# Feed-forward and down weights read in runs of four adjoining rows per DMA engine

### What is the reference?

```python
# D_MODEL = 2048, D_FF = 5632
x = x + rmsnorm(mix, norm_mix_post[l])

h = rmsnorm(x, norm_ffn_pre[l])
f = (jax.nn.silu(h @ w_gate[l]) * (h @ w_up[l])) @ w_down[l]
x = x + rmsnorm(f, norm_ffn_post[l])
```

### What was edited?

The two transfers of a wide unit from the feed-forward on no longer take the even and the odd rows. The 128 rows are seen as 16 runs of 8, one for each DMA engine; the first transfer takes the first four rows of each run, the second the last four. Partitions are as before: the first transfer fills the even ones, the second the odd ones. So partition 8e + 2r + q now holds channel 8e + 4q + r of its block. `h_row` and `hidden` are written with their columns in that order, by two VectorE instructions where there was one, and the gain `ffn_g` is loaded once more in that order. The last 512 rows of down, which come in narrow units, keep their order, as do all units before the feed-forward.

```diff
+DEALT = 2
+PD = P // DEALT
+ENGINES = 16
+ER = PD // ENGINES
...
             for q in range(2 if wide else 1):
                 slot = (turn + q) % SLOTS
-                lap[slot] += 1
+                if wide and n >= AT_FFN[0]:
+                    lap[slot] += 1
+                    transfers.append((n, slice(q, P, DEALT), slice(q * ER, (q + 1) * ER), slot, 16 * lap[slot]))
+                else:
+                    lap[slot] += 1
+                    rows = slice(q, P, 2) if wide else slice(0, P)
+                    transfers.append((n, rows, rows, slot, 16 * lap[slot]))
                 parts.append((slot, 16 * lap[slot]))
-                transfers.append((n, slice(q, P, 2) if wide else slice(0, P), *parts[-1]))
...
+        def source(n, rows):
+
+            src = stream[n][0]
+            if stream[n][1] <= STEP or n < AT_FFN[0]:
+                return src[rows, :]
+            return src.rearrange("(e s) c -> e s c", e=ENGINES)[:, rows, :]
...
-                sp.dma_start(ring[rows, at:at + size], src[rows, :]).then_inc(part_loaded[slot], 16)
+                sp.dma_start(ring[rows, at:at + size], source(n, src_rows)).then_inc(part_loaded[slot], 16)
...
+            for i in range(DEALT):
+                act.dma_start(ffn_g[slice(i, P, DEALT), :],
+                              params[:, PAT["ffn_g"]:PAT["ffn_g"] + KC]
+                              .rearrange("(e s) c -> e s c", e=ENGINES)[:, i * ER:(i + 1) * ER, :]).then_inc(ffn_g_loaded, 16)
...
+            def blocks(rows, q):
+
+                return rows.rearrange("p (b e q r) -> p b q e r", q=DEALT, r=ER, e=ENGINES)[:, :, q]
+
+            def dealt(rows, q):
+
+                return rows.rearrange("p (b e r q) -> p b q e r", q=DEALT, r=ER, e=ENGINES)[:, :, q]
...
-            dve.tensor_scalar(h_row[:, :], x_res[:, :], inv, None, ALU.mult).then_inc(h_scaled, 1)
+            for q in range(DEALT):
+                dve.tensor_scalar(dealt(h_row[:, :], q), blocks(x_res[:, :], q), inv, None, ALU.mult).then_inc(h_scaled, 1)
...
-                dve.tensor_tensor(hidden[:, i % 2, 0:width], ps[:, pass_banks(i)[1], 0:width], silu_gate[:, i % 2, 0:width],
-                                  ALU.mult).then_inc(hid_made, 1)
+                whole = width - P if i == len(PASSES) - 1 else width
+                for q in range(DEALT):
+                    dve.tensor_tensor(dealt(hidden[:, i % 2, 0:whole], q), blocks(ps[:, pass_banks(i)[1], 0:whole], q),
+                                      blocks(silu_gate[:, i % 2, 0:whole], q), ALU.mult).then_inc(hid_made, 1)
+                if whole < width:
+                    dve.tensor_tensor(hidden[:, i % 2, whole:width], ps[:, pass_banks(i)[1], whole:width],
+                                      silu_gate[:, i % 2, whole:width], ALU.mult).then_inc(hid_made, 1)
```

More of the change, by code:

```diff
@@ L159, in build @@
         skip = keep("skip", [P, HEADS, OWN])
+        ffn_g = keep("ffn_g", [P, KC])
         stat = keep("stat", [P, 36])
@@ L200, in build @@
         own_made, own_taken = sem("own_made"), sem("own_taken")
+        ffn_g_loaded = sem("ffn_g_loaded")
         post_loaded, post_spread, post_taken, stored = (sem("post_loaded"), sem("post_spread"), sem("post_taken"),
@@ L316, in _ @@
             sp.dma_start(dt_cols[:, :, :], w_dt).then_inc(dtw_loaded, 16)
-            for t, (n, rows, slot, landed) in enumerate(transfers):
+            for t, (n, rows, src_rows, slot, landed) in enumerate(transfers):
                 src, size = stream[n]
@@ L320, in _ @@
                 if t >= FLIGHT:
-                    _, _, earlier_slot, earlier_landed = transfers[must_have_landed(t)]
+                    _, _, _, earlier_slot, earlier_landed = transfers[must_have_landed(t)]
                     sp.wait_ge(part_loaded[earlier_slot], earlier_landed)
@@ L517, in _ @@
                 if i >= 2:
-                    act.wait_ge(hid_made, i - 1)
+                    act.wait_ge(hid_made, DEALT * (i - 1))
                 act.activation(silu_gate[:, i % 2, 0:width], ps[:, pass_banks(i)[0], 0:width], ACT.Silu).then_inc(gate_silu, 1)
@@ L727, in _ @@
             inv = inverse(1)
-            dve.tensor_scalar(h_row[:, :], x_res[:, :], inv, None, ALU.mult).then_inc(h_scaled, 1)
+            for q in range(DEALT):
+                dve.tensor_scalar(dealt(h_row[:, :], q), blocks(x_res[:, :], q), inv, None, ALU.mult).then_inc(h_scaled, 1)
             dve.wait_ge(h_turned, 1)
+            dve.wait_ge(ffn_g_loaded, 16 * DEALT)
             dve.tensor_tensor(h_t[:, :, :].rearrange("p (j c) t -> p c j t", j=TILES),
                               ps[:, HT_BANK, :].rearrange("p (c j t) -> p c j t", j=TILES, t=OWN),
-                              pcol("ffn_g", 0, KC).rearrange("p (j c) -> p c j", j=TILES).unsqueeze(3)
+                              ffn_g[:, :].rearrange("p (j c) -> p c j", j=TILES).unsqueeze(3)
                               .to_broadcast([P, KC // TILES, TILES, OWN]), ALU.mult).then_inc(h_ready, 1)
@@ L982, in _ @@
             join_sums(1)
-            pe.wait_ge(h_scaled, 1)
+            pe.wait_ge(h_scaled, DEALT)
             for b in range(RW // P):
@@ L993, in hid_turn @@
                 _, width = PASSES[i]
-                pe.wait_ge(hid_made, i + 1)
+                pe.wait_ge(hid_made, DEALT * (i + 1) + (i == len(PASSES) - 1))
                 if i >= 2:
@@ L1003, in _ @@
                 if i >= 2:
-                    pe.wait_ge(hid_made, i - 1)
+                    pe.wait_ge(hid_made, DEALT * (i - 1))
                 for n in range(KC // ku):
```

### Where does the old version spend its time?

The page is one execution under the profiler, slowest core; times in us unless marked ns, Lnnn a source line. Parts: engine busy times, 40 slices in busy tenths (PEclk is TensorE's granted clock), DMA queues, the critical chain, the costliest instruction groups (busy, mean ns, idle before and its releaser), DMA issues.

```text
span 599.3 us, 5697 instructions; the slowest of 8 cores (596.4 to 599.3 us)
## 1 busy us (share of the span) xinstructions
PE 363.9 (61%) x2553; PEld 183.1 (31%) x2553; DVE 65.5 (11%) x124; ACT 53.6 (9%) x108; POOL 6.1 (1%) x26
## 2 busy tenths in 40 slices
PE   2999999999965534454355434446456443553346
PEld 2867568487621101111011101112112222221123
DVE  2241010377300100000000000000000000000001
ACT  3242010221420200000000000000000100000000
POOL 3000000000000000000000000000000000000000
PEclk9999999999977776776767776786776677677768
DMA  8999999999999999999999999999999999999994
GB/s 236 339 325 332 337 334 339 340 336 355 338 343 342 346 346 344 324 352 349 337 350 343 338 348 337 336 344 349 344 341 346 344 348 347 328 344 336 348 315 182
DMA packets 10431, 200.22 MB, mean 334 GB/s; under 512 B 1700, under 2 KB 1956, under 8 KB 2344
## 3 DMA queue, kind: packets, MB, share of 16 engines
q1 hardware_dynamic: 10256, 199.63, 97.8%
q10 hardware_dynamic: 152, 0.24, 0.2%
HBM read 199.60 MB, written 0.26 MB: 333 GB/s over the span
## 4 chain that ended last, share of the span: by engine, by line
DMA 78%; PE 21%; DVE 0%; ACT 0%; issue 0%; DVEq 0%; SPq 0%; ACTq 0%
DMA ring<-in_w_ffn 45%; DMA ring<-in_w_down 20%; PE ps L833 12%; DMA ring<-in_w_out 8%; PE ps L811 5%; DMA ring<-in_w_last 2%; PE ps L775 2%; DMA x_rows<-in_x_win 1%; PE ps L821 1%; DMA ring<-in_w_end 1%; PE ps L785 0%; PE ps L887 0%; DVE xs_t L533 0%; ACT x_t L398 0%; PE ps L848 0%
## 5 line engine op out<-in xcount | busy, mean ns | idle before, releaser
L1011 PE MATMUL ps<-ring,h_t 128*32 128x512 f32 (+1 forms) x768 | 128.7, 837 | 134.0 <-DMA ring<-in_w_ffn 134.0
L1011 PEld LDWEIGHTS ps<-ring,h_t 128*32 128x32 f32 x768 | 35.0, 155 | 225.8 <-issue 224.5
L943 PE MATMUL ps<-ring,hid_t 128*32 128x256 f32 x704 | 61.7, 522 | 67.2 <-DMA ring<-in_w_down 65.3
L833 PE MATMUL ps<-x_t,ring 128*128 128x256 f32 x384 | 84.6, 380 | 0.0
L833 PEld LDWEIGHTS ps<-x_t,ring 128*128 128x128 f32 x384 | 72.6, 190 | 12.5 <-issue 2.9
L943 PEld LDWEIGHTS ps<-ring,hid_t 128*32 128x32 f32 x704 | 31.2, 148 | 97.3 <-issue 89.8
L740 DVE TENSOR_TENSOR hidden<-ps,silu_gate 128x512 f32<-128x512 f32 (+1 forms) x3 | 1.9, 648 | 261.9 <-PE ps L1011 261.9
L811 PE MATMUL ps<-ring,x_t 128*64 128x512 f32 x128 | 28.3, 595 | 0.0
L519 ACT ACTIVATE silu_gate<-ps 128x512 f32<-128x512 f32 (+1 forms) x3 | 1.7, 561 | 240.6 <-PE ps L1011 240.6
L943 PE MATMUL ps<-ring,y_t 128*32 128x512 f32 x64 | 11.0, 850 | 13.2 <-DMA ring<-in_w_out 13.2
L775 PE MATMUL ps<-turn_by,x_rows 128*128 128x128 f32 x64 | 10.1, 336 | 11.0 <-DVE turn_by L543 11.0
(11 more groups left out here) (157 smaller groups left out, 140.2 us busy)
## 6 DMA issues: line engine op xcount, KB each, us to landing
ring<-in_w_ffn SPq DMA_DIRECT2D x32, 2048.0 KB, 24.6
ring<-in_w_down SPq DMA_DIRECT2D x20, 2048.0 KB, 24.5
ring<-in_w_ffn SPq DMA_DIRECT2D x16, 1536.0 KB, 18.2
ring<-in_w_glu SPq DMA_DIRECT2D x8, 2048.0 KB, 19.3
ring<-in_w_out SPq DMA_DIRECT2D x8, 2048.0 KB, 24.4
ring<-in_w_blocks SPq DMA_DIRECT2D x6, 2048.0 KB, 18.8
ring<-in_w_z SPq DMA_DIRECT2D x4, 2048.0 KB, 18.7
ring<-in_w_c SPq DMA_DIRECT2D x2, 2048.0 KB, 18.8
```

Source lines behind the costliest of these rows:

```text
L833: last = pe.matmul(ps[:, block_bank(m), 0:WIN], w[:, b, k, :], x_t[:, k, :], start=(k == 0), stop=(k == KC - 1))
L943: last = pe.matmul(tile(bank, j)[:, 0:width], chunk, w[:, i, j, b, :], start=(first and i == 0), stop=(final and i == len(chunks) - 1))
L1011: last = pe.matmul(tile(pass_banks(i)[g], j)[:, 0:width], h_t[:, k, :], w[:, g, j, :], start=(k == 0), stop=(k == KC - 1))
```

### How long did it take before?

| | before |
|---|---|
| time, median of 3 runs | 615.11 us (602.23 to 615.49) |
| profiled execution, time | 601.05 us |
| its span on core 4 | 599.3 us (596.4 to 599.3 over the cores) |
| TensorE matmul busy | 363.9 us, 61% |
| VectorE (DVE) busy | 65.5 us, 11% |
| DMA traffic | 200.22 MB, mean 334 GB/s |
| chain that ended last | DMA 78%, TensorE 21% |

### Faster or slower?

Slower: a run takes 36.5% more time than it did.

| | before | after |
|---|---|---|
| time, median of 8 runs each | 601.25 us | 820.89 us |
| range | 599.42 to 615.49 | 816.22 to 826.54 |
| ratio, 95% interval | | 1.3652 [1.3613, 1.3692] |
| profiled execution | 601.05 us | 816.22 us |
| span of its slowest core | 599.3 us | 814.5 us |

The kernel became slower by more than a third. (The three runs before with a median of 615.11 us are among the eight; five more lay between 599.42 and 601.76 us.) These are lines of the page after: the span, the rate in 40 equal slices, the chain that ended last, and the transfers (count, KB each, median us from issue to landing).

The account below looks back on a forecast made before the run. The weight stream bounds the kernel: 134.2 MB of wide units take 390 us at 344 GB/s, and the rate was expected to stay. So no change was forecast: 602 us, beside 602.23 us before, range 591 to 616 us.

Parts of the forecast that it names:

- That the stream of weights bounds the kernel: From 220 to 575 us the DMA engines are fully busy at 340 to 344 GB/s; only another rate changes the time.
- That the work on chip does not matter: At the turn into the feed-forward, extra DVE pieces and small gain loads cost under 1 us, little of it reaching the stream.
- That only the order changes in which an engine reads its rows, and that adjoining rows run as narrow units (one transfer of 128 adjoining rows) do: Wide feed-forward and down units: bytes, transfers, 32 KB rows stay; adjoining rows show no gain, 6.2 to 6.4 against 6.1 us per 2 MiB.
- The rival, that the new source pattern drops the stream to 329 GB/s and the kernel takes 620 us: Feed-forward and down stream at the slowest narrow stretch's rate, 408 us instead of 390; slower by over 2% had chance 0.08.

### Why was the prediction wrong?

The forecast was no change, 602 us with a range of 591 to 616; the kernel took 820.89 us against 601.25.

- **That the stream of weights bounds the kernel: right.** The time after follows from the bytes and the new rate: the 134.2 MB of wide feed-forward and down weights take 390 us at 344 GB/s and 602 us at 223 GB/s, 212 us more; the times differ by 219.6 us.
- **That the work on chip does not matter: right.** With the channels dealt on chip as changed, but even and odd rows read as before, the kernel took 598.29 us beside 597.93 us.
- **That only the order changes in which an engine reads its rows, and that adjoining rows run as narrow units (one transfer of 128 adjoining rows) do: the step that failed.** Narrow units show how such a plain pattern runs; which rows each engine gets of it stands in no row of the trace, and was assumed. The step looked at the change from the HBM side alone and took for granted that each engine goes on writing where it wrote. From the HBM side it was even right: with each transfer reading 64 adjoining rows in a plain pattern the kernel took 601.57 us. But the new source pattern is not 64 equally spaced rows; it is 16 runs of 4, and the rate fell with that, from 341 to 344 GB/s to 224 on the slowest core. Runs of two rows, 32 of them, took 602.04 us. Runs of four, 16 of them, took 816.49 us 260 KB apart, and 820.19 us 128 KB apart, at the addresses where the plain pattern took 601.57 us, but for 256 bytes more behind each run.
- **The rival, that the new source pattern drops the stream to 329 GB/s and the kernel takes 620 us: the right place, the wrong size, and no mechanism.** It took its rate from the slowest stretch of narrow units in the trace before, 329 GB/s, and the pattern brought one that no such stretch had shown, about 220 GB/s.

**The main cause.** The rate hangs on which SBUF partitions are written together, and transfers whose source pattern is 16 runs of four rows are slow into the even and odd partitions that the kernel fills. With the same pattern, but both transfers of a unit writing partitions 32 to 95, the slowest core ran at 327 to 342 GB/s and the kernel took 625.42 us; with both writing the even partitions, it ran at 208 to 221 GB/s and took 828.53 us. (Both kernels read the second half of each unit and leave out its multiplication.) The loss needs no such pattern: the kernel before, with the plain transfers of each unit turned to partitions 0 to 63 and then 64 to 127, ran at 212 GB/s and took 841.68 us.

How this comes about is inferred, as no record tells which engine moved which row. Where 16 is the outermost count, engine e seems to take run e whole, four rows, and to write partitions 8e, 8e + 2, 8e + 4 and 8e + 6 (one higher in the second transfer). Partitions 0 to 63 together were slow and 32 to 95 were not; this fits if partitions that lie 32 apart in one half of 64 share a path. Engines e and e + 4 of one half write partitions 32 apart, so while the two stay in step, each finds the other on its path. The packets fit: on the slowest core nearly every row of 32 KB took 2.25 to 2.43 us, where the best row before took 1213 ns. Sharing two by two, 16 engines would move as much as eight at 32,768 B / 1213 ns = 27.0 GB/s, 216 GB/s by estimate, beside the 212 to 224 GB/s measured on the slowest cores. Into 32 to 95, engine e would write the four neighbours 32 + 4e to 35 + 4e and have their path for itself, and the quickest packets take 1213 ns as before.

The Trainium skill, in "SBUF — State Buffer", section "Door 1: The DMA port swizzle", describes such paths: 16 ports, each for two groups of four neighbouring partitions that lie 32 apart, with the two halves of 64 on different ports. By that map partitions 0 to 63 reach eight ports and 32 to 95 all sixteen, four partitions each; the traces agree, with 212 GB/s into 0 to 63 and 64 to 127, and 327 to 342 into 32 to 95. The even partitions reach all sixteen by it as well, and 16 runs of four still ran at 208 to 221 GB/s into them; so what a transfer reaches over its whole length did not decide here, which fits a limit by what the engines write at one time.

The Trainium skill, in "DMA: Bandwidth & Descriptors", section "Why a DMA increments its semaphore by 16 and not by 1", says that the number of engines comes from the slowest dimension of both patterns; by it all the patterns tried here use 16 engines. The trace agrees: the DMA share, a mean over the core's 16 engines, was 1.00 where the rate was 224 GB/s.

What stays open: why some cores get back to 348 GB/s (spans of 653.5 to 814.5 us in one execution), which would fit if their engines fell out of step; and how the plain patterns of 64 rows are dealt to the engines, so that the same even partitions take them at the full rate. Neither was tried.

### What carries over to other kernels?

A transfer into SBUF has two sides, and the partitions that its engines write at one time can bound it: with 64 partitions per transfer, even ones in a plain pattern ran at 340 to 346 GB/s, 32 to 95 in 16 runs of four at 327 to 342, and 0 to 63 and then 64 to 127 in a plain pattern at 212. When only the shape of a source pattern changes, with bytes, rows and packets alike, ask whether the rows are still dealt to the engines as before, and look at the quickest packets: if none reaches the best time of before (2245 ns against 1213 ns here, on the slowest core), the engines may be sharing a path. Where transfers are queued all the time, as here, such a loss of rate goes into the time in full.

### What did the runs show of the hardware?

- The same 64 partitions can be good for one pattern and bad for another: the even ones ran at 338 to 346 GB/s with 64 equally spaced rows or 32 runs of two, and at 208 to 221 GB/s with 16 runs of four (slowest cores).
- A core can leave the low rate by itself, and fall back. In the changed kernel core 5 went from 235 GB/s at 220 to 300 us to 348 at 380 to 460 us, while core 0 stayed at 219 to 225 from 220 to 760 us. With both transfers of a unit written into the even partitions, core 3 went from 254 GB/s at 220 to 260 us to 319 at 300 to 340 us and was back at 205 at 380 to 420 us.
- Distances in HBM made no difference here: plain patterns were fast with rows 32 KB and 64 KB apart (601.57 and 598.29 us), and 16 runs of four rows were slow with the runs 128, 256 and 260 KB apart (820.19, 820.89 and 816.49 us).
